# A decoder block on eight cores: x loaded from an array of each core's own in the loaded layout, nine products of constants ahead of the jump, squares added on VectorE

**Profiler page.** How to read it: one execution, slowest core, us unless ns; L and a number is a source line. 1 busy time by engine, 2 the same in 40 slices (tenths; PEclk the granted TensorE clock), 3 DMA queues, 4 the chain that set the end, 5 groups by cost and what they waited for, 6 DMA issues and landing times.

```text
span 644.5 us, 10302 instructions; the slowest of 8 cores (600.8 to 644.5 us)
## 1 busy us (share of the span) xinstructions
PE 622.6 (97%) x4328; PEld 573.5 (89%) x4328; DVE 293.3 (45%) x473; ACT 202.0 (31%) x310; POOL 147.1 (23%) x140
## 2 busy tenths in 40 slices
PE   2999999999999999999999999999999999999995
PEld 1789898787999988899988799999899999999984
DVE  3687452644222322332222443247438677556752
ACT  4634303313110201120010320036565466444422
POOL 0000006533230121440030501010008994000000
PEclk9999999999999999999999999999999999999998
DMA  7740014002100102010011010066555556555641
GB/s 217 247 131 1 2 46 150 1 2 66 65 2 2 66 0 66 23 44 1 1 66 65 2 66 1 1 234 235 190 192 158 168 170 190 175 188 183 190 182 65
DMA packets 20565, 62.07 MB, mean 96 GB/s; under 512 B 2082, under 2 KB 4130, under 8 KB 20514
## 3 DMA queue, kind: packets, MB, share of 16 engines
q1 hardware_dynamic: 20226, 60.84, 29.4%
q10 hardware_dynamic: 288, 0.52, 0.2%
HBM read 60.31 MB, written 1.05 MB: 95 GB/s over the span
## 4 chain that ended last, share of the span: by engine, by line
PE 95%; DMA 2%; issue 1%; ACT 1%; POOL 1%; DVE 1%; SPq 0%; POOLq 0%; ACTq 0%
PE bank L1371 17%; PE bank L1373 17%; PE bank L1372 17%; PE bank L1361 8%; PE bank L1360 8%; PE bank L1362 8%; PE bank L1437 4%; PE bank L1412 4%; PE bank L1420 2%; PE bank L1305 1%; PE bank L1306 1%; PE bank L1307 1%; DMA first_x_raw<-xT 1%; PE bank L1331 1%; PE bank L1332 1%
## 5 line engine op out<-in xcount | busy, mean ns | idle before, releaser
L1371 PE MATMUL bank<-first_x_r,first_w_hi_r 128*128 128x256 f32 (+1 forms) x480 | 166.1, 346 | 14.2 <-DVE first_w_lo_r L740 12.8
L1373 PE MATMUL bank<-first_x_r,first_w_lo_r 128*128 128x256 f32 (+1 forms) x480 | 157.3, 328 | 0.9 <-issue 0.9
L1372 PE MATMUL bank<-first_x_r,first_w_hi_r 128*128 128x256 f32 (+1 forms) x480 | 157.3, 328 | 0.0
L1360 PE MATMUL bank<-first_w_hi_r,first_x_r 128*128 128x256 f32 x448 | 133.6, 298 | 0.0
L1361 PE MATMUL bank<-first_w_lo_r,first_x_r 128*128 128x256 f32 x448 | 126.7, 283 | 0.0
L1362 PE MATMUL bank<-first_w_hi_r,first_x_r 128*128 128x256 f32 x448 | 126.7, 283 | 0.0
L1371 PEld LDWEIGHTS bank<-first_x_r,first_w_hi_r 128*128 128x128 f32 x480 | 91.8, 191 | 24.6 <-DVE first_w_lo_r L740 12.8
L1372 PEld LDWEIGHTS bank<-first_x_r,first_w_hi_r 128*128 128x128 f32 x480 | 91.8, 191 | 10.2 <-issue 3.6
L1373 PEld LDWEIGHTS bank<-first_x_r,first_w_lo_r 128*128 128x128 f32 x480 | 91.6, 191 | 9.4 <-issue 1.3
L887 ACT ACTIVATE core_a<-bank 128x512 f32<-128x512 f32 (+2 forms) x40 | 19.6, 491 | 254.4 <-PE bank L1412 254.4
L1361 PEld LDWEIGHTS bank<-first_w_lo_r,first_x_r 128*128 128x128 f32 x448 | 85.8, 192 | 3.7 <-issue 3.6
(11 more groups left out here) (151 smaller groups left out, 947.9 us busy)
## 6 DMA issues: line engine op xcount, KB each, us to landing
first_raw<-w_all SPq DMA_DIRECT2D x56, 512.0 KB, 4.1
core_raw<-w_all SPq DMA_DIRECT2D x36, 512.0 KB, 4.5
core_x_raw<-xT SPq DMA_DIRECT2D x8, 512.0 KB, 9.2
first_x_raw<-xT SPq DMA_DIRECT2D x4, 512.0 KB, 10.4
first_raw<-w_first SPq DMA_DIRECT2D x4, 512.0 KB, 10.9
core_x_raw<-xT SPq DMA_DIRECT2D x4, 256.0 KB, 2.8
core_u<-x_rows SPq DMA_DIRECT2D x2, 512.0 KB, 5.6
core_w_s<-w_s SPq DMA_DIRECT2D x1, 512.0 KB, 7.5
```

Of the source, the lines that this page charges most:

```text
L1360: pe.matmul(by_tile(out), x_hi, hi, start=start, stop=False)
L1371: pe.matmul(place, w_hi, hi, start=start, stop=False)
L1372: pe.matmul(place, w_hi, lo, start=False, stop=False)
L1373: ins = pe.matmul(place, w_lo, hi, start=False, stop=stop)
```

**Timings so far.**

| | us |
|---|---|
| median of 3 runs | 648.63 (648.23 to 649.37) |
| profiled execution | 646.3 |
| span of the slowest core, core 2 | 644.5 |
| spans of cores 0, 1, 3 | 638.0, 613.4, 624.2 |
| spans of cores 4, 5, 6, 7 | 625.6, 612.5, 600.8, 633.1 |
| TensorE busy on core 2 | 622.6 (97%) |
| VectorE, ScalarE, GpSimd busy on core 2 | 293.3, 202.0, 147.1 |

**Task.**

```python
h = rms_norm(x, norm_in)                       # x: 1 x 2048 x 1024, float32
proj = einsum('bsd,de->bse', h, w_in)          # 9 x 1024 columns
u_a, v_a, z_a, q_b, k_b, v_b, z_b, gate_a, gate_b = split(proj)
v_a = rms_norm(gelu(v_a), norm_v)
y_a = gelu(u_a) * (tril(W_s) @ v_a + b_s) * silu(z_a)   # in chunks of 128 positions
y_b = stick_breaking_attention(q_b, k_b, v_b) * silu(z_b)  # 8 heads, strictly causal
merged = sigmoid(gate_a) * (y_a @ w_o_gmlp) + sigmoid(gate_b) * (y_b @ w_o_sb)
out = rms_norm(x + merged @ w_out, norm_final)
```

**Change tried.** x comes from `x_parts`, an input of each core's own that the host fills in the layout of the loaded pieces: 128 partitions, each with the two blocks of a piece side by side. TensorE does nine products of constants into a bank that is not yet in use, after the constants are set and before it reads its core's number and jumps. On the cores without pairs the squares of the later runs are added on VectorE instead of GpSimd; the sum of the second run is held in the place of `xg` where that is free, so a sum waits for the last sum in the same place alone; and the averaging product of a run is put two quarter jobs earlier.

```diff
+WARM_MATMULS = 9
@@ x_phase, cores without pairs
-                    ev += x[0] + mm[:2] + before + mm[2:4] + [("ss", t)] + x[1] + mm[4:6] + [("root", t)] + splits
+                    ev += x[0] + mm[:2] + before + [("ss", t)] + mm[2:4] + x[1] + [("root", t)] + splits + mm[4:6]
@@ place
+        own_run = len(self.runs) - 1
+        self.sum_place = ["first_sum"] + ["xg" if not self.split_own and t == 1 < own_run - 1 else "yb" for t in range(1, own_run + 1)]
+        self.sum_before = [max((u for u in range(t) if self.sum_place[u] == self.sum_place[t]), default=None)
+                           for t in range(len(self.runs))]
@@ load_first
-        sp.dma_start(place.rearrange("p (k c) -> p k c", k=CHUNK_K),
-                     xT[c * CHUNK_K:(c + 1) * CHUNK_K, :, 0:CW].rearrange("k p c -> p k c")).then_inc(s.x_loaded[c], 16)
+        sp.dma_start(place, x_parts[c]).then_inc(s.x_loaded[c], 16)
@@ new
+def warm_up(pe, first, s, bank):
+
+    pe.wait_ge(s.ones_set, 3)
+    for _ in range(WARM_MATMULS):
+        pe.matmul(by_tile(bank[:, :]), first.ones, first.mean_ones.unsqueeze(1).broadcast_to([P, CW // P, P]), start=True, stop=True)
@@ sync_program, load_x
-        place = m.x_raw[c][:, 0:CHUNK_K * (b - a) * P].rearrange("p (k c) -> p k c", k=CHUNK_K)
-        sp.dma_start(place, xT[part * CHUNK_K:(part + 1) * CHUNK_K, :, a * P:b * P].rearrange("k p c -> p k c"))\
-            .then_inc(s.x_loaded[plan.x_sem[c]], 16)
+        words = CHUNK_K * (b - a) * P
+        sp.dma_start(m.x_raw[c][:, 0:words], x_parts[c][:, 0:words]).then_inc(s.x_loaded[plan.x_sem[c]], 16)
@@ scalar_program, split_x
-            act.wait_ge(s.sums_done, t)
+            if plan.sum_before[t] is not None:
+                act.wait_ge(s.sums_done, plan.sum_before[t] + 1)
@@ gpsimd_program
-        if e[0] == "x":
-            if e[1] >= PARTS and not plan.pair:
-                add_square(pool, plan, m, s, e[1])
@@ vector_program, split_x
-        if plan.pair:
-            add_square(dve, plan, m, s, c)
+        add_square(c)
@@ block.tensor
+            warm_up(pe, first, s, banks[6])
             choose(pe, "pe", own_core(pe), lambda plan, m: tensor_program(pe, plan, m, s))
```

More of the change, by code:

```diff
@@ L574, in __init__ @@
         yb = words("yb", slot)
-        self.square_sum = [first.sum] + [yb[:, 0:CHUNK_K * CW]] * (len(plan.runs) - 1)
-        self.xg = words("xg", slot, by_k, k=KT) if not plan.split_own else None
+        xg = None if plan.split_own else words("xg", slot)
+        self.xg = None if plan.split_own else xg.rearrange(by_k, k=KT)
+        sums = {"first_sum": first.sum, "yb": yb[:, 0:CHUNK_K * CW], "xg": xg}
+        self.square_sum = [sums[name] for name in plan.sum_place]
         self.ident, self.older, self.ones, self.mean_ones = first.ident, first.older, first.ones, first.mean_ones
@@ L676, in __init__, with load_first @@
         self.diag_x_done = sem("diag_x_done")
-def load_first(sp, first, s, xT, w_first, gains):
+def load_first(sp, first, s, x_parts, w_first, gains):
     def load_weight(w):
@@ L773, in set_consts, with sync_program @@
                        channel_multiplier=-1).then_inc(s.consts_set, 1)
-def sync_program(sp, plan, m, s, first, xT, x_rows, w_all, gain_row, w_s, b_s, out):
+def warm_up(pe, first, s, bank):
+    pe.wait_ge(s.ones_set, 3)
+    for _ in range(WARM_MATMULS):
+        pe.matmul(by_tile(bank[:, :]), first.ones, first.mean_ones.unsqueeze(1).broadcast_to([P, CW // P, P]), start=True, stop=True)
+def sync_program(sp, plan, m, s, first, x_parts, x_rows, w_all, gain_row, w_s, b_s, out):
     first_mixer = plan.late_w + 5
@@ L781, in load_x @@
     def load_x(c):
-        (t, part), (a, b) = plan.chunks[c], plan.runs[plan.chunks[c][0]]
+        a, b = plan.runs[plan.chunks[c][0]]
         before = plan.x_before[c]
@@ L826, in chunk_views @@
     return part * CHUNK_K, a, b, raw
[L829 to L842, removed]
 def scalar_program(act, plan, m, s, out):
@@ L1006, in gpsimd_program @@
     for e in plan.events:
-        if e[0] == "x":
-            if e[1] >= PARTS and not plan.pair:
-                add_square(pool, plan, m, s, e[1])
-        elif e[0] == "split":
+        if e[0] == "split":
             if e[1] >= plan.x_weights:
@@ L1052, in vector_program, with add_square @@
     slot = m.slot
+    def add_square(c):
+        (t, part), (a, b) = plan.chunks[c], plan.runs[plan.chunks[c][0]]
+        width = (b - a) * P
+        total = m.square_sum[t][:, 0:CHUNK_K * width]
+        if part:
+            dve.wait_ge(s.act_squared, c + 1)
+            if part > 1:
+                dve.wait_ge(s.squares_added, t * PARTS + part - 1)
+            dve.tensor_tensor(total, total, m.squares[(t * (PARTS - 1) + part - 1) % 2][:, 0:CHUNK_K * width], ALU.add)\
+                .then_inc(s.squares_added, 1)
+        if part == PARTS - 1:
+            dve.wait_ge(s.squares_added, (t + 1) * PARTS - 1)
+            dve.tensor_tensor(total[:, 0:width], total[:, 0:width], total[:, width:2 * width], ALU.add).then_inc(s.squares_added, 1)
     def split_x(c):
@@ L1475, in tensor_program, with hybrid_block @@
             mix(e)
-def hybrid_block(nc, core_id, xT, x_rows, w_first, w_all, gains, gain_row, w_s, b_s, out):
+def hybrid_block(nc, core_id, x_parts, x_rows, w_first, w_all, gains, gain_row, w_s, b_s, out):
     plans = [Plan(core) for core in range(CORES)]
@@ L1523, in _ @@
             sp.dma_start(core_sb[0:1, 0:1], core_id).then_inc(s.core_loaded, 16)
-            load_first(sp, first, s, xT, w_first, gains)
-            choose(sp, "sp", own_core(sp), lambda plan, m: sync_program(sp, plan, m, s, first, xT, x_rows, w_all, gain_row, w_s, b_s, out))
+            load_first(sp, first, s, x_parts, w_first, gains)
+            choose(sp, "sp", own_core(sp), lambda plan, m: sync_program(sp, plan, m, s, first, x_parts, x_rows, w_all, gain_row, w_s, b_s, out))
         @block.gpsimd
@@ L1570 @@
     w_sT = np.ascontiguousarray(np.asarray(w_s)[0].transpose(0, 2, 1))
-    arrays = {"xT": xT, "x_rows": x_rows, "w_all": w_all, "gain_row": np.asarray(norm_final).reshape(1, D), "gains": np.ascontiguousarray(gains), "w_s": w_sT,
+    arrays = {"x_rows": x_rows, "w_all": w_all, "gain_row": np.asarray(norm_final).reshape(1, D), "gains": np.ascontiguousarray(gains), "w_s": w_sT,
               "b_s": np.ascontiguousarray(np.asarray(b_s)[0])}
@@ L1575 @@
     core_id = nc.dram_tensor("core_id", [1, 1], I32, kind="ExternalInput").ap()
+    x_parts = nc.dram_tensor("x_parts", [PARTS * PARTS, P, CHUNK_K * CW], F32, kind="ExternalInput").ap()
     w_first = nc.dram_tensor("w_first", [FIRST_WEIGHTS, P, KT * P], F32, kind="ExternalInput").ap()
@@ L1578, with parts @@
     out = nc.dram_tensor("out", [MOST, D], F32, kind="ExternalOutput").ap()
-    hybrid_block(nc, core_id, ins["xT"], ins["x_rows"], w_first, ins["w_all"], ins["gains"], ins["gain_row"], ins["w_s"], ins["b_s"], out)
+    hybrid_block(nc, core_id, x_parts, ins["x_rows"], w_first, ins["w_all"], ins["gains"], ins["gain_row"], ins["w_s"], ins["b_s"], out)
     sources = {True: [K, K + 1, V, V + 1], False: [K, V, V, V]}
     firsts = [w_all[sources[Plan(core).pair]] for core in range(CORES)]
-    maps = [{**arrays, "core_id": np.array([[core]], np.int32), "w_first": firsts[core]} for core in range(CORES)]
+    def parts(plan):
+        out = np.zeros((PARTS * PARTS, P, CHUNK_K * CW), np.float32)
+        for c, (t, part) in enumerate(plan.chunks):
+            a, b = plan.runs[t]
+            piece = xT[part * CHUNK_K:(part + 1) * CHUNK_K, :, a * P:b * P].transpose(1, 0, 2).reshape(P, -1)
+            out[c, :, 0:piece.shape[1]] = piece
+        return out
+    pieces = [parts(Plan(core)) for core in range(CORES)]
+    maps = [{**arrays, "x_parts": pieces[core], "core_id": np.array([[core]], np.int32), "w_first": firsts[core]} for core in range(CORES)]
     r = run_bass_kernel_spmd(nc, maps, core_ids=list(range(CORES)))
```

**Forecast.** Core 2 was taken to bound the kernel, with TensorE unbroken from about 18 us. Of 1.8 + 0.6 us about 1.9 us would be kept: 648.6 - 1.9 = 646.7 us, 8 times in 10 between 644.8 and 648.9 us.

**Effect.** Run time went down by 0.59%.

The change makes the kernel faster: 644.37 us against 648.29 us, medians of ten runs each; the ratio is 0.9941, with a 95% interval of 0.9927 to 0.9955, so 3.8 us less. The whole change run once more, beside new runs of the kernel before, gave 0.9945 (0.9925 to 0.9965).

The account below looks back on a forecast made before the run.

Parts of the forecast that it names:

- The sum of squares caps the gain: Core 2's start: squares' sum ready at 25.5 us, TensorE wants it at 26.8 us, so about 1.9 us is kept.
- Core 2 sets the end: Core 2 ends last at 644.5 us, core 0 6.5 us behind; from about 18 us its chain is unbroken TensorE.
- Nine products at half speed: Core 2's first products of x on TensorE: 0.43 instead of 0.23 us each until 16.63 us, a 1.8 us loss.
- The constants end near 11.2 us: TensorE before its jump: products of constants start at about 1.6 us and end near 11.2 us, before x is split.
- Each piece lands 0.3 to 1.0 us sooner: Loading of x: one contiguous stretch per partition instead of two brings the 8.8 us landing 0.3 to 1.0 us earlier.
- Cores 0 and 1 gain or lose some us that do not count: Squares move from GpSimd to busy VectorE there: some us either way, but core 0 has 6.5 us to spare.
- The way to the other side: TensorE jumps at about 11 us, fetching its program while queues are full: about 650.2 us; slower by over 0.2% 0.09.

**Why the prediction was right in its direction and wrong in its size.**

The forecast was 646.7 us, 1.9 us less than before, with 644.8 us as the lower end; measured were 644.37 us, 3.8 us less. The main cause is the start of core 2, the slowest core. The product that averages the squares of x, behind core 2's first 48 products of x, started at 26.79 and 29.51 us in two traces of its old program, and at 25.73 and 24.32 us in two traces of the whole change, while the rest of the span is 617.4 us within 0.4 us in all eight traces. Both parts were needed for this. With the new layout alone the ratio to the kernel before was 0.9996 (0.9979 to 1.0013) and core 2's median span 0.9 us less, as TensorE was still busy with slow products when the sum of squares was ready. With the constants alone the ratio was 0.9972 (0.9952 to 0.9992) and core 2's span 1.6 us less, as TensorE then waited for the sum. Together they gave ratios of 0.9941 and 0.9945 and, in the second of these, a span 3.1 us less. The three ratios of one part each multiply to 0.9974; whether the excess is more than the scatter of these intervals, the times alone do not settle.

- *The sum of squares caps the gain: 1.3 us that TensorE is behind it, plus 0.6 us for sooner pieces of x, leave 1.9 us.* This is the step that failed: the mechanism was right, and both terms of the sum were too small. In both traces of the whole change the averaging product waits 0.4 us for the sum, so the cap is real. But the 1.3 us were read from one execution; in a second trace of core 2's old program (with only the squares of other cores moved) TensorE reached the sum 2.7 us after it was ready (29.51 against 26.77 us). And the sum is ready 1.25 us sooner on core 2, in the mean of two traces each, and 1.6 us sooner in the median of the eight cores. On core 2 the averaging product starts 3.1 us sooner, where the forecast had 1.9; 3.1 us lie inside the intervals of both ratios of the whole change.
- *Core 2 sets the end, and from about 18 us on it is TensorE without a break.* Right for the kernel before. After the change the chain runs through the sum of squares until 25.7 us, and from there on it is the same again, as the constant rest shows.
- *Nine products at half speed, a loss of 1.8 us, which the constants take over.* The loss was right for the one trace it was read from, but too small as a forecast: in five traces without the constants nine, ten, ten, eighteen and eighteen products were slow, and eighteen cost about 4.0 us, with a stop of 0.99 and 1.27 us among them. This is why TensorE can be 2.7 us behind the sum. The stop, 0.89 us in the trace of before, goes with the constants too; the prediction took it as a cost to fear and not as one to gain. The slow products run at the lower of TensorE's two levels (512 columns in 0.43 us are 1.2 per ns, against 2.2 per ns in 0.23 us), although the row of granted clock shows 1.00 for that stretch. The Trainium skill, "TensorE: Matmul & The Clock Gate", section "What's actually happening", says that the number of slow matmuls at the start of one kernel differs from run to run, and gives 6, 11 and 14; the nine to eighteen here agree with it in kind.
- *The constants end near 11.2 us.* They ended at 12.34 and 11.15 us on core 2 in the two traces of the whole change. The later end cost little, since TensorE then waited for the second piece of x.
- *Each piece lands 0.3 to 1.0 us sooner, since a partition gets one stretch instead of two.* Mis-sized, no row was given for it, and the reason was wrong. Over the eight cores the first split of x started 1.6 us sooner and the sum of squares was ready 1.6 us sooner. With own arrays but the old rows of 2 KB nearly all of this was there (sum ready at a median of 24.9 us, against 24.6 with 4 KB rows and 26.6 before).
- *Cores 0 and 1 gain or lose some us that do not count.* Right: core 0 went from 638.0 to 623.9 us in the profiled executions, and with only the squares moved to VectorE the time was unchanged (1.0006, 0.9987 to 1.0025).
- *The way to the other side: TensorE jumps only after the constants and fetches its program late.* It did not come true, but a late jump is real and dearer than the 650.2 us given for it. With a mere wait in place of the constants the kernel took 652.41 us, and core 2's first product started at 18.84 us, 8.5 us after the wait ended and 7.0 us after its data. With the whole change the first products start at 11.1 to 12.9 us on all cores, at most about 1 us after the constants end. So if the jump takes as long there, most of it went on while the constants ran. That TensorE's sequencer runs ahead of its queued products and jumps early is what this suggests; no record shows the moment of the jump. The Trainium skill, "Runtime: NRT & Kernel Launch", section "Instruction fetch mechanics", says that a taken branch to a place outside what has been fetched makes the engine wait for a DMA fetch of it; the 8.5 us agree with that, but no trace shows the fetch itself.

**What to carry to other kernels.**

A first stage that one trace shows is one draw: here the start of core 2 (its averaging product) moved by 2.7 us between two traces of its old program, most of the whole gain of 3.8 us, so size such a term from all cores and several runs. Where two paths meet (here TensorE's products and the sum of squares), speeding up one alone gains only until the other sets the time (0.9 and 1.6 us here, 3.1 us together), so an experiment with one part alone can understate it. Nine products of constants ahead of the jump paid for themselves, but a mere wait at the same place made the kernel 8.1 us slower than they did.

**What the runs showed of the hardware that was not expected.**

- With a wait in place of the constants, a jump out of the shared code took 8.5 us from release to first product on core 2 while the DMA engines were full (7.0 us of it with the data in place), and showed no delay on core 0, whose program lies next.
- Giving each core its own copy of the x that all had read from one array made the first split of x start 1.7 us sooner (7.4 against 9.1 us, median of the eight cores) with rows of 2 KB in both; whether the sharing or the 8 KB between rows was the cause is open.
- On core 5 the first product started at 19.2 to 21.0 us in all four traces without the constants and without the wait, at 11.1 to 12.6 us in the three with the constants, and at 25.3 us with the wait. The core is not the slowest, and why it alone was late was not looked into.
- In two traces without the constants the products of x stayed slow through eleven of them and the stop behind them, 6.1 us from 13.35 to 19.45 us in the one with only the squares moved, before they got fast seven products later. The stop does not always keep the speed down: with the wait in place of the constants ten products were slow, and they were fast right after a stop of 1.13 us. What decides it, no run here shows.
